# Tile-wise post-norms, mLSTM gaps computed inside the delta-net chunks, and the mLSTM and its output projection in one block

### What does this kernel compute?

```python
def first_block(x, ...):
    for i in range(DEPTH):                        # state space, then attention
        h = rmsnorm(x, pre_norm[i])
        y = mamba2_mixer(h, ...) if i % N_MIXERS == 0 else swa_sink_mixer(h, ...)
        x = x + rmsnorm(y, post_norm[i])
    return x

def gated_delta_rule(q, k, v, log_alpha, beta):   # its scan over chunks
    ...
    def step(state, xs):
        u_c, w_c, qk_c, qd_c, kd_c, gl_c = xs
        v_new = u_c - w_c @ state
        o = qd_c @ state + qk_c @ v_new
        state = state * gl_c[..., None, None] + jnp.einsum('bhld,bhle->bhde', kd_c, v_new)
        return state, o

def mlstm_chunkwise(q, k, v, log_i, log_f):       # its scan over chunks
    ...
    def step(carry, xs):
        c, n, m = carry
        q_c, k_c, v_c, b_c, d_c, qk_c, dl_c = xs
        inter = b_c + m[..., None]
        m_t = jnp.maximum(inter, jnp.max(d_c, axis=-1))
        p = qk_c * jnp.exp(d_c - m_t[..., None])
        sc = jnp.exp(inter - m_t)
        num = sc[..., None] * (q_c @ c) + p @ v_c
        den = sc * jnp.einsum('bhld,bhd->bhl', q_c, n) + jnp.sum(p, axis=-1)
        h = num / jnp.maximum(jnp.abs(den), jnp.exp(-m_t))[..., None]
        ...

def hybrid_mixer(h, ...):
    ...
    go = gated_delta_rule(gq, gk, gv, log_alpha, beta)
    go = rmsnorm_2(go, gdn_norm_w) * jax.nn.silu(g_z)
    mh = mlstm_chunkwise(mq, mk, mv, log_i, log_f)
    mh = rmsnorm_2(mh, mlstm_norm_w) * jax.nn.sigmoid(m_o)
    mixed = jnp.concatenate([go, mh], axis=-1)
    return mixed @ w_out

def second_block(x, mem, ...):
    x = x + hybrid_mixer(rmsnorm_2(x, norm_mix_w), ...)
    x = x + memory_cross_attention(rmsnorm_2(x, norm_xa_w), rmsnorm_2(mem, norm_mem_w), ...)
    x = x + peer_ffn(rmsnorm_2(x, norm_ffn_w), ...)
    return rmsnorm_2(x, norm_final_w)
```

### What does the change do?

Norms by tile, gaps beside the delta chunks, one block for mLSTM and output.

In `NormedOut` ScalarE takes a root for each tile straight from its sums (Sqrt with the first half's mean as bias), and VectorE adds a tile as soon as its second half is weighed. In `delta_net` TensorE, ScalarE and GpSimd compute the mLSTM's `fade` of one chunk during the next delta chunk, GpSimd multiplies the delta state by its decay in place of VectorE, and all four chunks use the same lower banks. `mlstm` and `hybrid_out_cross_in` become one block without a barrier in between (the barrier now stands between `delta_net` and this block): the heads are transposed in pieces between the mLSTM's chunks and inside the first two steps of the projection, which uses its banks in another order; the delta heads are both gated and scaled by GpSimd, ahead of the splitting of the first two weight units. A part of the diff:

```diff
...
+def tokens_out(m, pe, chunks, kt, lhs, tiles, done, before_bank, bank_of, ready=None, after=nothing, between=every_tile):
...
+                between(c, kk, t)
...
+    def bank_of(self, ch, t):
+        return self.m.banks[UPPER + t if ch else LOWER + (t + 2) % 4]
+
     def turn_bank(self, k):
-        return self.m.banks[UPPER + k % 4]
-
-    def tensor(self, pe, before_bank=nothing, beside=nothing):
+        return self.m.banks[LOWER + k % 4]
...
+                if t == 0 and k >= 4:
+                    pe.wait_ge(self.weighed, TT + k - 3)
                 self.turn.tensor(pe, k, t)
...
+        def weigh(ch, t):
+            here = slice(ch * 512, (ch + 1) * 512)
+            dve.wait_ge(self.squared, TT * ch + t + 1)
+            dve.tensor_tensor(y[:, t, here], self.bank_of(ch, t)[:, :], self.gain_row[:, here], ALU.mult).then_inc(self.weighed, 1)
+
+        def add(t):
+            dve.wait_ge(self.root_ready, t + 1)
+            step(dve.reciprocal(st[:, 0, t:t + 1], st[:, 2, t:t + 1]))
+            dve.wait_ge(self.weighed, TT + t + 1)
+            dve.scalar_tensor_tensor(resid[:, t, :], y[:, t, :], st[:, 0, t:t + 1], resid[:, t, :], ALU.mult, ALU.add)\
+               .then_inc(self.added, 1)
+
...
+        for t in range(TT):
...
+            dve.tensor_scalar(st[:, 1, :], self.sums[:, 0, :], 1.0 / D, EPS, ALU.mult, ALU.add).then_inc(self.half_mean, 1)
...
+            dve.scalar_tensor_tensor(st[:, 1, :], self.sums[:, 0, :], 1.0 / D, self.extra, ALU.mult, ALU.add).then_inc(self.half_mean, 1)
+        weigh(1, 0)
+        add(0)
+        weigh(1, 1)
+        weigh(1, 2)
+        add(1)
+        weigh(1, 3)
+        add(2)
+        add(3)
...
+        def square(ch, t):
+            self.wait(act, ch, t)
+            act.activation(self.junk[:, t, ch * 512:(ch + 1) * 512], self.bank_of(ch, t)[:, :], ACT.Square,
+                           accum_out=self.sums[:, ch, t:t + 1]).then_inc(self.squared, 1)
+
+        for t in range(TT):
+            square(0, t)
+        act.wait_ge(self.half_mean, 1)
+
+        act.activation(self.root_junk[:, :], self.stat[:, 1, :], ACT.Sqrt)
+        for t in range(TT):
+            square(1, t)
+            act.wait_ge(self.squared, TT + t + 1)
+            act.activation(self.stat[:, 2, t:t + 1], self.sums[:, 1, t:t + 1], ACT.Sqrt, bias=self.stat[:, 1, t:t + 1], scale=1.0 / D)\
+               .then_inc(self.root_ready, 1)
...
         with ExitStack() as c2:
-            delta_net(m, c2, conved, mixed, small, gates, rows[:, 0:2, :], norm)
+            fade = delta_net(m, c2, conved, mixed, small, gates, rows[:, 0:2, :], norm)
+        m.clear_signals()
         with ExitStack() as c2:
-            mlstm(m, c2, conved, mixed, v_one, gates, norm)
-        m.clear_signals()
-        buffers = hybrid_out_cross_in(m, mixed, h_gate, conved)
+            buffers = mlstm_out_cross_in(m, c2, conved, mixed, v_one, gates, norm, h_gate, fade)
     return buffers
...
+        bw, bq, bo, bs = m.banks[LOWER:LOWER + 4]
+        gap_bank = lambda ch: m.banks[UPPER + ch]
 
...
+            def fade_of(ch):
+                act.wait_ge(m_done, ch + 1)
+                for h in range(MH):
+                    gap = act.activation(fade[:, ch, h, :], gap_bank(ch)[:, h * P:(h + 1) * P], ACT.Relu,
+                                         bias=gates.minus_g[:, ch * MH + h:ch * MH + h + 1])
+                gap.then_inc(gap_ready, 1)
+                act.wait_ge(gap_ready, ch + 1)
+                act.activation(fade[:, ch, :, :], fade[:, ch, :, :], ACT.Exp, scale=-1.0).then_inc(fade_ready, 1)
+
+            for t in range(LAST_CH):
                 act.wait_ge(out_read, t + 1)
                 norm.scalar_squares(act, t, 0)
-            gates.scalar_weights(act, m.banks[3])
+                fade_of(t)
+            gates.scalar_weights(act, bs)
+            fade_of(LAST_CH)
             act.wait_ge(out_read, TT)
-            norm.scalar_squares(act, TT - 1, 0)
+            norm.scalar_squares(act, LAST_CH, 0)
+
+        @block.gpsimd
+        def _(pool):
+            for ch in range(TT):
+                if 0 < ch < LAST_CH:
+                    pool.wait_ge(state_ready, ch)
+                    pool.wait_ge(old_done, ch)
+                    pool.tensor_tensor(per4(state[:, :]), per4(state[:, :]), spread(whole[:, ch * GH:(ch + 1) * GH], GD), ALU.mult)\
+                        .then_inc(faded, 1)
+                if ch > 0:
+                    pool.wait_ge(fade_ready, ch)
+                    pool.tensor_tensor(fade[:, ch - 1, :, :], fade[:, ch - 1, :, :], again(m.upto[:, :], MH), ALU.mult)\
+                        .then_inc(low_ready, 1)
+            pool.wait_ge(fade_ready, TT)
+            pool.tensor_tensor(fade[:, LAST_CH, :, :], fade[:, LAST_CH, :, :], again(m.upto[:, :], MH), ALU.mult)\
+                .then_inc(low_ready, 1)
 
         @block.tensor
         def _(pe):
+            def gaps(ch):
+                pe.wait_ge(gates.m_ready, ch + 1)
+                pe.matmul(gap_bank(ch)[:, :], m.ones[:, :], gates.M_diag[:, ch, :, :].rearrange("p h n -> p (h n)"),
+                          start=True, stop=True).then_inc(m_done, 1)
+
+            def products(ch):
+                pe.wait_ge(gap_ready, ch + 1)
+                for h in range(MH):
+                    mm = pe.matmul(gap_bank(ch)[:, h * P:(h + 1) * P], mls_k[:, h, ch * P:(ch + 1) * P],
+                                   mls_q[:, h, ch * P:(ch + 1) * P], start=True, stop=True)
+                mm.then_inc(qk_done, 1)
+
+            gates.tensor_turn(pe, m.banks[UPPER], m.banks[UPPER + 1])
             for ch in range(TT):
...
                 if ch > 0:
                     pe.wait_ge(state_ready, ch)
...
                     for h in range(GH):
                         mm = pe.matmul(head(bw, h), mat(w_t, ch, h), head(state, h), start=True, stop=True)
...
                     mm.then_inc(old_done, 1)
+                    gaps(ch - 1)
                     pe.wait_ge(new_ready, ch)
-                for h in range(GH):
-                    mm = pe.matmul(head(bs, h), k_tok[:, ch, h, :], mat(u, ch, h), start=True, stop=True)
-                mm.then_inc(sum_done, 1)
+                if ch < LAST_CH:
+                    for h in range(GH):
+                        mm = pe.matmul(head(bs, h), k_tok[:, ch, h, :], mat(u, ch, h), start=True, stop=True)
+                    mm.then_inc(sum_done, 1)
+                if ch > 0:
+                    pe.wait_ge(out_read, ch)
                 for h in range(GH):
                     mm = pe.matmul(head(bo, h), mat(qk_t, ch, h), mat(u, ch, h), start=True, stop=True)
                 mm.then_inc(new_done, 1)
-            gates.tensor_weights(pe, m.banks[3])
+                if ch > 0:
+                    products(ch - 1)
+            gaps(LAST_CH)
+            gates.tensor_weights(pe, bs)
+            products(LAST_CH)
 
...
+                    continue
+                dve.wait_ge(w_done, ch)
+                dve.tensor_tensor(u[:, ch, :], u[:, ch, :], bw[:, :], ALU.subtract).then_inc(new_ready, 1)
+                dve.wait_ge(old_done, ch)
+                step(dve.tensor_tensor(per4(old), per4(bq[:, :]), spread(grow[:, mine], GD), ALU.mult))
+                if ch < LAST_CH:
+                    dve.wait_ge(sum_done, ch + 1)
+                    dve.wait_ge(faded, ch)
+                    dve.tensor_tensor(state[:, :], state[:, :], bs[:, :], ALU.add).then_inc(state_ready, 1)
+                else:
+                    gates.vector_maxima(dve, step, ch)
+                    gates.vector_rows(dve, step)
+                dve.wait_ge(new_done, ch + 1)
+                dve.scalar_tensor_tensor(mixed[:, ch, 0:GH, :], per4(old), GD ** -0.5, per4(bo[:, :]), ALU.mult, ALU.add)\
+                   .then_inc(out_read, 1)
+                if ch < LAST_CH:
+                    gates.vector_maxima(dve, step, ch)
             gates.vector_w_end(dve)
...
+        dve.tensor_tensor(self.M_diag[0:MH, ch, :, :], again(part(MX, ch), MH), spread(self.m.ident[0:MH, 0:MH], P), ALU.mult)\
+           .then_inc(self.m_ready, 1)
...
+    def gpsimd_gate(self, pool, step, t):
         _, here, gate, _ = self.part(t, 0)
         flat = here.rearrange("p h d -> p (h d)")
-        pool.wait_ge(self.scaled, t + 1)
-        pool.tensor_tensor(flat, flat, gate, ALU.mult).then_inc(self.gated, 1)
+        step(pool.tensor_tensor(flat, flat, gate, ALU.mult))
+
+    def gpsimd_scale(self, pool, t):
+        _, here, _, rstd = self.part(t, 0)
+        pool.tensor_tensor(here, here, spread(rstd, GD), ALU.mult).then_inc(self.gated, 1)
...
+class HeadTurn(PlainTurn):
+
+
+    def tensor_tile(self, pe, ks, ts):
+        for k in ks:
+            for t in ts:
+                mm = pe.transpose(self.banks[k][:, t * P:(t + 1) * P], self.src[:, t, k * P:(k + 1) * P], self.m.ident[:, :])
+            if ts[-1] == TT - 1:
+                mm.then_inc(self.turned_in_bank, 1)
+
+    def scalar_tiles(self, act, ks):
```

(138 more changed lines are left out.)

165 lines of the change are left out of this document (35 added, 130 removed).

### What does the profiler show before the change?

One profiled execution on the slowest core, in us unless ns is written; L12 is line 12 of the kernel. 1 busy time (PEld: TensorE's weight loads), 2 busy tenths in 40 slices (PEclk: granted clock), 3 DMA queues, 4 the chain that ended last, 5 costly groups with the idle time before them and its releaser, 6 DMA issues.

```text
span 2646.2 us, 28238 instructions
## 1 busy us (share of the span) xinstructions
PE 2305.7 (87%) x9220; PEld 1520.1 (57%) x9220; DVE 1559.6 (59%) x3366; ACT 696.8 (26%) x1908; POOL 1483.9 (56%) x1035
## 2 busy tenths in 40 slices
PE   9999999999999999698989888888777777777776
PEld 7888888788878879585844444443233332222222
DVE  1266781434431678523487887877778776555555
ACT  2111431315422240523322222222223222111112
POOL 6777567667567752473755655655444444333341
PEclk9999999999999999899999999999999999999999
DMA  4222002222322200121499999999999999999996
GB/s 148 96 95 95 17 33 88 100 92 81 105 76 94 100 33 1 48 88 35 170 364 420 421 421 421 406 416 418 421 422 422 421 421 421 421 422 421 421 422 252
DMA packets 105898, 646.35 MB, mean 244 GB/s; under 512 B 12720, under 2 KB 15152, under 8 KB 39600
## 3 DMA queue, kind: packets, MB, share of 16 engines
q0 software_dynamic: 73728, 536.90, 49.0%
q1 hardware_dynamic: 31776, 106.87, 11.7%
q10 hardware_dynamic: 272, 1.05, 0.1%
HBM read 640.58 MB, written 4.19 MB: 244 GB/s over the span
## 4 chain that ended last, share of the span: by engine, by line
DMA 32%; PE 11%; DVE 5%; POOL 2%; issue 1%; ACT 1%; POOLq 0%; DVEq 0%
DMA peer_row<-in_peer_uv,peer_ids 32%; PE bank L3428 8%; DVE peer_row L3373 2%; PE bank L2933 1%; PE bank L3093 1%; POOL peer_row L3350 1%; POOL w_parts L232 1%; ACT peer_diag L3407 1%; DVE peer_weight L3365 1%; PE bank L3055 0%; POOL w_parts L228 0%; DVE peer_top_i L2777 0%; DVE peer_top_v L2773 0%; DVE peer_place L2777 0%; DVE peer_sc_left L2780 0%
## 5 line engine op out<-in xcount | busy, mean ns | idle before, releaser
L3428 PE MATMUL bank<-peer_row,peer_diag 128*128 128x512 f32 x2048 | 969.6, 619 | 260.7 <-ACT peer_diag L3407 259.3
L3350 POOL DMA_INDIRECT peer_row<-in_peer_uv,peer_ids x512 | 581.2, 1135 | 657.9 <-PE bank L3428 620.2
L3428 PEld LDWEIGHTS bank<-peer_row,peer_diag 128*128 128x128 f32 x2048 | 382.0, 195 | 817.0 <-ACT peer_diag L3407 421.9
L3373 DVE CUSTOM_DVE_ANT_0 peer_row<-peer_row,peer_h_tok 128x1024 f32<-128x1024 f32 x512 | 641.1, 1256 | 334.0 <-DMA peer_row<-in_peer_uv,peer_ids 333.3
L209 POOL TENSOR_TENSOR w_parts<-ring,zero 128x1024 fp32r<-128x1024 f32 x132 | 249.9, 1893 | 151.9 <-PE bank L260 79.1
L212 POOL TENSOR_TENSOR w_parts<-ring,w_parts 128x1024 fp32r<-128x1024 f32 x132 | 316.1, 2395 | 25.3 <-POOL w_parts L209 25.3
L3411 ACT ACTIVATE peer_acts<-peer_dots 128x2 f32<-128x2 f32 x256 | 52.1, 204 | 741.3 <-DVE peer_dots L3373 741.3
L3407 ACT ACTIVATE peer_diag<-ident,peer_weight 128x128 f32<-128x128 f32 x512 | 177.5, 394 | 225.0 <-DVE peer_weight L3365 224.8
L228 POOL TENSOR_TENSOR w_parts<-ring,zero 128x1024 fp32r<-128x1024 f32 x38 | 72.9, 1918 | 157.4 <-SPq L2339 64.9
L260 PE MATMUL bank<-ssm_h_high,w_parts 128*128 128x512 f32 x512 | 157.9, 389 | 0.0
L232 POOL TENSOR_TENSOR w_parts<-ring,w_parts 128x1024 fp32r<-128x1024 f32 x38 | 101.0, 2658 | 24.3 <-DVE resid L568 21.5
(11 more groups left out here) (586 smaller groups left out, 3744.3 us busy)
## 6 DMA issues: line engine op xcount, KB each, us to landing
ring<-in_weights SPq DMA_DIRECT2D x180, 512.0 KB, 3.2
peer_row<-in_peer_uv,peer_ids POOLq DMA_INDIRECT x512, 24.2
resid<-in_x SPq DMA_DIRECT2D x4, 512.0 KB, 5.7
out<-resid SPq DMA_DIRECT2D x4, 512.0 KB, 7.8
xa_mem<-in_mem ACTq DMA_DIRECT2D x1, 1024.0 KB, 5.1
xa_kept<-xa_v_out SPq DMA_DIRECT2D x1, 1024.0 KB, 8.0
xa_kept<-xa_k_out SPq DMA_DIRECT2D x1, 1024.0 KB, 3.9
xa_v<-xa_kept SPq DMA_DIRECT2D x1, 1024.0 KB, 4.8
```

The costliest lines, as they stand in the source:

```text
L3350: pool.indirect_dma_start(self.rows[row][:, :], None, self.m.ins["peer_uv"], bass.IndirectOffsetOnAxis(ap=self.choice.ids[:, t, slot:slot ...
L3373: dot = dve.tensor_tensor_reduce(mine, mine, self.tokens(slot_of(j)[0]), 1.0, 0.0, ALU.mult, ALU.add, self.dots[:, h % 4, r:r + 1])
L3428: mm = pe.matmul(self.m.banks[2 * t + half][:, :], self.diag[:, j % (2 * GROUP), :], self.rows[row][:, D + half * 512:D + (half + 1) * 512 ...
```

### What were the times without the change?

| what | value |
|---|---|
| median of 3 runs | 2646.87 us (2641.82 to 2647.13) |
| profiled execution, its own time | 2647.89 us |
| its span | 2646.2 us |
| mean granted clock of TensorE | 0.976 |
| busy: PE / PEld / DVE / ACT / POOL | 87 / 57 / 59 / 26 / 56 % of the span |
| DMA, mean over the span | 244 GB/s |
| largest part of the chain that ended last | DMA `peer_row`<-`in_peer_uv`,`peer_ids`, 32% |

### What happened to the run time?

Faster: a run takes 0.54% less time than it did.

| | before | changed |
|---|---|---|
| median | 2647.0 us (2641.82 to 2647.75, 4 runs) | 2630.86 us (2628.95 to 2635.68, 4 runs) |
| ratio to before | | 0.9946, 95% interval 0.9933 to 0.9958 |
| span of the profiled execution | 2646.2 us | 2628.7 us |
| busy PE / PEld / DVE / ACT / POOL | 87 / 57 / 59 / 26 / 56 % | 88 / 58 / 60 / 26 / 57 % |
| mean granted clock of TensorE | 0.976 | 0.978 |

What follows compares the result with a forecast made beforehand. Up to the gathers one chain of stages bounds the kernel, with TensorE waiting for VectorE, ScalarE and GpSimd where the change acts. Terms 6.5 + 9 + 4.5 - 2.5 = 17.5 us saved give 2629.5 us, range 2620 to 2639.

Steps and rivals of the forecast that it cites:

- The first term: mLSTM block: fade ready beforehand gives back about 10 us; the wait for weighed keys leaves 6 to 7 us won.
- The second term: Output projection: transposes ahead of time and a first unit beside the last mLSTM chunk win 8 to 10 us.
- The third term: Post-norms: about half of 4.87 us of adds after the root hidden, 2 to 2.5 us each, 4 to 5 in all.
- The fourth term: Delta loop: no gain counted; last chunk's fade, mask and moved barrier cost 2 to 3 us at its end.
- The strongest case against a gain: Post-norms: up to 8 table loads each, about 20 us over forecast, near 2653 us; held unlikely, slower 0.04.

### Why was the prediction right in its sum, and off in its terms?

The forecast was 2629.5 us (2620 to 2639), and the kernel took 2630.86 us, 16.1 us less than before by the medians. The direction and the sum held. The four terms were each off, the first by all of its gain, and it was luck that the errors cancelled: the forecast added 6.5 + 9 + 4.5 - 2.5 us, and the timelines show -0.5 + 16.2 + 6.9 - 3.9.

**The main cause.** Up to the gathers the kernel is one chain of stages, and the changed kernel shortens it by 18.7 us between marks: 6.9 in the two post-norms and 11.8 in the hybrid mixer. The mixer's part is mainly the overlap of the output projection with the mLSTM's last chunks: with the projection held until the last head was gated, the mixer's stretch from the first delta state to the end of the first column chunk was 84.56 us, against 75.64 in the changed kernel and 87.49 before. So 8.9 of the 11.8 us are the overlap, in place; by time that kernel took 2636.65 us, 4.5 us more than the changed one with intervals that overlap, so the size rests on the timelines. About 1.6 of the 8.9 us are TensorE's clock (an estimate from its products behind 10.26 us of idle time). The norms alone, put into the kernel before, made it 4.2 us faster (1.6 to 6.9).

**The first term, the mLSTM block, said 6 to 7 us won by having the fade ready.** The first mLSTM state did come 9.1 us sooner (5.48 us after the delta heads' statistics instead of 14.60). But the forecast stopped there and left out what was put between the chunks: from that state to the last head gate the changed kernel takes 28.81 us, before 19.24. Net, the block won nothing (33.84 us from the statistics to the last gate before, 34.29 after). The cause is GpSimd's weight splits, which before ran almost wholly while VectorE was idle. Now they run beside VectorE's chunk work, and products of two SBUF operands, and a TENSOR_SCALAR with one, last until the split ends: 1.74 us for a 128x4 product that takes 0.16, 2.35 for a 128x4 TENSOR_SCALAR that takes 0.14, 2.83 for a 128x516 product that takes 0.70, in all 7.6 us between the first state and the last chunk's add. The rest of this stretch is as before: it took 13.88 us before, with 2.7 us of holds by GpSimd's shorter gate products, and 19.74 now, with 7.6 by splits and 0.7 by such a product. Behind the last chunk's add a third split holds two more small instructions, 3.6 us in all; with the projection held, that split came later, and from the last chunk's add to the last gate were 5.53 us instead of 9.07 (5.36 before). With those two units copied by DMA instead of split, their low parts left out, that stretch fell from 19.74 to 13.10 us, the instructions were back at 0.14 to 0.70 us, and the kernel took 2621.8 us, a ratio to before of 0.9914 against the changed kernel's 0.9946. VectorE's adds with one operand in PSUM were not held: two of 128x258 took 0.75 us together beside a running GpSimd product (0.76 in the kernel before). The Trainium skill, page "SBUF — State Buffer", section "Who interferes with whom", says that VectorE with two SBUF inputs, or in a 2-port mode, and GpSimd reading SBUF exclude each other for a whole instruction, and that whoever came first holds the pair. The trace agrees: the held instructions on 4 numbers end 0.01 to 0.03 us behind the end of the split, and the one on 516, whose own work is longer, 0.55 us behind.

The same term put the 8.0 us of idle VectorE down to the masked fade, which GpSimd delivers behind its weight splits. With the masks put ahead of the splits in the kernel before, the first state came only 0.25 us sooner after the statistics and the time stayed (ratio 0.9992, 0.9983 to 1.0002): TensorE's products and ScalarE's fades and key copies were nearly as late. Only in the kernels that take the fades out of the block did the state come early (5.48 us after the statistics in the changed kernel, 5.02 with the fades computed behind the delta loop).

**The second term, the output, said 8 to 10 us.** From the last head gate to the end of the first column chunk the kernel took 31.19 us before and takes 15.02 now, 16.2 us less. The term counted the first unit's 5.44 us and some transposes, and said that the last head gate still holds the second unit. That step failed: in the changed kernel both the first unit and three of four tiles of the second (18 products, 4.1 us) are done about when the last head is gated, and only the last tile waits. Part of the remainder is TensorE's clock. In the kernel before TensorE stood idle for 9.6 us ahead of the transposes, and then:

```profile
1112.67 3.65 PE L1249 MATMUL bank<-ident,hyb_mixed 128*128 128x128 f32 x16 [9.63 <-PEq L134]
```

```profile
1111.00:1120.00 9.00, 7.33 (x28) 6.28 (x28) 3.27 (x6) 2.75 (x4) 0.00 (x0) 0.57 0.68 269
```

Those are the kernel before, TensorE's timeline and the busy times of a stretch (PE, PEld, DVE, ACT, POOL, then the granted clock, DMA share and GB/s): 0.57 of full speed, so most of the stretch was at the lower of the two levels, and 16 transposes took 3.65 us. In the changed kernel the granted clock around the same work is 1.00, and 8 transposes take 1.09 us (the same two views):

```profile
1092.00:1100.00 8.00, 7.24 (x39) 5.75 (x37) 7.11 (x14) 3.92 (x20) 7.77 (x8) 1.00 0.09 28
```

```profile
1093.44 1.09 PE L2416 MATMUL bank<-ident,hyb_mixed 128*128 128x128 f32 x8 [0.75 <-DVEq L2637]
```

How much of the 16 us is the clock was not tested by a run. An estimate from rows: the 16 transposes took 3.60 us up to the first product, against about 1.8 at the pace of the faster ones, and the first six products 2.57 us against 1.36, so about 3 us.

**The third term, the norms, said 4 to 5 us in all.** The stretches shrank by 2.8 and 4.0 us, 6.9 together. The hiding of the adds was sized about right: from the start of the last tile's square to the end of the last add were 7.2 us before and are 4.8 now, in both norms, so 2.3 each. The rest, 0.5 and 1.7 us, lies behind the last add, where fewer transposes are left and the clock is higher: in the second norm of the kernel before, the 32 transposes behind 3.67 us of idle TensorE took 6.55 us at a granted clock of 0.66 (765 to 775 us). In the first norm the same 32 took 5.18 us at 0.81 (474 to 483 us). In the changed kernel they come in four groups, tile by tile, with idle times of at most 1.4 us and a granted clock of 1.00, and after the last add only 8 are left, 1.09 us. The strongest case against a gain, a table load of 1.28 us at each change between squares and roots, did not come true: no load stands between them in either norm. The load of 1.28 us is now taken once in each norm, ahead of the second chunk's squares. The Trainium skill, page "ScalarE: Activation LUTs", section "What ACT_TABLE_LOAD costs", gives about 1283 ns for one load, and about 2.66 us with a drain for every switch to a different set. The trace's 1.28 us agrees with the first. It does not show the drain: in the kernel before, the load starts 0.03 us behind the read of the last sum, and the root starts 0.06 us behind the load. And it shows no switch between Square and Sqrt.

**The fourth term, the delta loop, said no gain in the loop and 2 to 3 us lost at its end.** Measured are 3.9 lost, and all of it at the end. From the first delta state to the last product of the search for the maxima both kernels take 18.01 us. Within that, the period of two of the chunks went from 5.10 and 5.17 us to 5.34 and 6.45, with 0.97 us of waiting for the state's sum in each and, in the longer one, a 0.27 us instruction that lasted 1.29 us beside GpSimd's mask; the changed kernel wins this back by leaving out the last chunk's state, which nothing reads, and by taking that chunk's maxima ahead of its output. So the forecast was right to count nothing there. From that product to the statistics are 8.32 us instead of 4.45. The forecast's causes are found: 3.0 us of the difference lie behind ScalarE's instruction on `mls_weights`, where the last chunk's fade, its mask and the barrier now stand. What it left out is 0.9 us ahead of that instruction, where a 128x16 product of VectorE lasted 1.13 us instead of 0.16 beside the mask of the chunk before.

With gaps, fades and masks all behind the loop the period was 5.17 us again and the same 18.01 us were 15.90, but the statistics came 3.3 us later, so beside the chunks is still the better place. With the gap product put behind the state's sum on TensorE the kernel took 2631.1 us and the period was 6.40 us: the wait only moved.

**What stays open.** The timelines sum to 18.7 us at the end of the first column chunk, the timed runs give 14.3 (11 to 18). The part of the profiled executions behind the projection varied between 1477 and 1485 us from kernel to kernel, though its code is the same in all of them. So the few us between a timeline and a time are not explained by one trace, here and with the projection held (8.9 against 4.5 us) or two units copied by DMA (6.4 against 8.5).

### What carries over to other kernels?

Before work of GpSimd is moved beside VectorE's chain, list which of VectorE's instructions there have two operands in SBUF, and the TENSOR_SCALARs with one: each can cost up to the length of the GpSimd instruction that it meets, however small it is. Long GpSimd instructions belong where VectorE is idle or reads PSUM. The kernel before had its first two splits there, and the changed one gave that up, for 6.4 us in place. And when a stage waits, look at what the other engines would make it wait for next: an idle time that is put down to one engine may have two more behind it, and then only taking the whole work out of the stage helps.

### What did the runs show of the hardware that was not expected?

- A VectorE product of 128x4 took 1.74 and 1.81 us beside a GpSimd instruction and 0.16 us without it, and ended 0.01 us after that instruction did. What such a small instruction costs is set by the length of the holder and not by its own size.
- Not every instruction that stays in SBUF was held: a RECIPROCAL of 128x4, which reads one operand, at 1098.02 us took 0.18 us beside a GpSimd product of 1.20 us that had started at 1097.92.
- Around 3.7 us of idle TensorE the granted clock was 0.81 in the first norm of the kernel before (474 to 483 us) and 0.66 in the second (765 to 775 us), behind 9.6 us it was 0.57 in the output block (1111 to 1120 us). In the changed kernel, with the same work in pieces, it was 1.00 in all three places, and with only the norms changed 1.00 in both norms. Filling TensorE's idle time paid twice.
